# Second gate of an expert layer moved onto the rows of each expert pair; order of VectorE's work in a pair changed

### What does this kernel compute?

```python
def hier_moe(h, w_rg, w_re, w_gate, w_up, w_down):
    ...            # gates (B, L, N_EXPERTS): a group by top 1, two experts in it by top 2
    a = jax.nn.silu(h @ w_gate) * (h @ w_up)
    a = (a.reshape(B, L, N_EXPERTS, D_EXPERT) * gates[..., None].astype(a.dtype)).reshape(B, L, N_EXPERTS * D_EXPERT)
    return a @ w_down
...
        h = modulate(rmsnorm(x, p['g_ffn'][l]), sh2, sc2)
        x = x + g2 * hier_moe(h, p['w_rg'][l], p['w_re'][l], p['w_e_gate'][l], p['w_e_up'][l], p['w_e_down'][l])
```

### Which lines change?

g2 no longer multiplies the sums. For each layer a matrix of gates by row (128 rows of a pair by 1024 features: 56 prompt rows and 8 sample rows, twice) is built once: VectorE writes it feature by feature (gate_cols), TensorE transposes it in eight transposes, ScalarE copies it to SBUF (row_gate). VectorE multiplies both halves of Y by it on the way to SBUF; ScalarE's copy of the first half goes. An addition is then one instruction on 264 columns. In a pair, the additions follow gate times up directly, and the copies of sorted rows (take_windows) follow the additions. The squares behind the last pair wait for the emptied bank of their columns.

```diff
--- before.py
+++ after.py
@@ -240,6 +240,8 @@
                 for i in range(2):
                     t.add(("spread", l, i), (X0, X1)[i])
                 t.add(("sample_gates", l), X2)
+                for i in range(2):
+                    t.add(("row_gate", l, i), (M, X2)[i])
             else:
                 for k in range(4):
                     t.add(("sum", l, p - 1, k), 4 + k)
@@ -426,7 +428,10 @@
         y_sb = me.take(D)
         sq_at = me.at
         h_tok = me.take(TC, D)
+        gate_cols = h_tok.rearrange("p c n -> p (c n)")[:, 0:D].rearrange("p (k e n) -> p k e n", k=KT, e=2)
+        me.take(KT * T - TC * D)
         pick = me.take(TC, PICKS)
+        row_gate = pick.rearrange("p c n -> p (c n)")
         keys = me.take(2 * TP)
         gates = me.take(2 * TP)
         match = me.take(2 * TP)
@@ -534,6 +539,7 @@
         chosen_ready = sem("chosen_ready")
         pick_ready = sem("pick_ready")
         gates_ready = sem("gates_ready")
+        gate_cols_ready = sem("gate_cols_ready")
         match_ready = sem("match_ready")
         far_known = sem("far_known")
         windows_ready = sem("windows_ready")
@@ -1150,6 +1156,16 @@
                         mm(ps[:, 0:PAIRS], c_("spread", NS)[:, e * P:(e + 1) * P], by_pair[:, e, :], e == 0, e == 1,
                            full if e else None)
 
+                def gates_by_row():
+
+                    pe.wait_ge(gate_cols_ready, l + 1)
+                    for i in range(2):
+                        ps, full = begin(("row_gate", l, i))
+                        for k in range(4):
+                            ins = nc.tensor.transpose(ps[:, k * P:(k + 1) * P],
+                                                      gate_cols[:, 4 * i + k].rearrange("p e n -> p (e n)"), ident)
+                        ins.then_inc(full, 1)
+
                 def add_rows(p, ks):
 
                     if ks[0] == 0:
@@ -1174,6 +1190,7 @@
                                    j * k == 3, full if j * k * e == 3 else None)
                     if p == 0:
                         spread_routes()
+                        gates_by_row()
                     else:
                         add_rows(p - 1, range(0, 4))
                     ps, full = begin(("aT", l, p))
@@ -1435,7 +1452,10 @@
                     copy(mrow[:, (MODS[g][2] + i) % 2, :], ps[:, 0:256]).then_inc(free(("row", g, i)), 1)
 
             def square_pair(r, i, sq):
-                act.wait_ge(x_pair, 4 * (r - 1) + i + 1)
+                if r % 2 == 0 and i < 3:
+                    moved(act, ("sum", r // 2 - 1, PAIRS - 1, 2 * i + 1))
+                else:
+                    act.wait_ge(x_pair, (0, 4, 5, 9)[r - 1] + (i if r % 2 else 0) + 1)
                 pair = slice(2 * i, 2 * i + 2)
                 nc.scalar.activation(sq[:, pair, :], x[:, pair, :], ACT.Square).then_inc(sq_pair, 1)
 
@@ -1575,10 +1595,11 @@
                     if p == 0:
                         ps = result(act, ("spread", l, 1))
                         copy(gates, ps[:]).then_inc(free(("spread", l, 1)), 1)
+                        for i in range(2):
+                            ps = result(act, ("row_gate", l, i))
+                            copy(row_gate[:, i * 512:(i + 1) * 512], ps[:]).then_inc(free(("row_gate", l, i)), 1)
                     ps = result(act, ("aT", l, p))
                     copy(aff_T, ps[:, 0:2 * P].rearrange("p (m n) -> p m n", m=2)).then_inc(free(("aT", l, p)), 1)
-                    ps = result(act, ("Y", l, p, 0))
-                    copy(y_sb[:, 0:512], ps[:]).then_inc(free(("Y", l, p, 0)), 1)
                 for i in range(3):
                     square_pair(2 + 2 * l, i, sq_last)
                 with act.If(further(act, l) > 0):
@@ -2080,40 +2101,25 @@
                 gate = mod[l][:, 8 * GT2:8 * GT2 + 8, :]
 
                 def add_rows(p):
+                    if p:
+                        moved(dve, ("sum", l, p - 1, KT - 1))
                     for k in range(KT):
                         ps = result(dve, ("sum", l, p, k))
-                        step(tt(ms[:, k, :], ps[:, TP:T], gate[:, k, 1:NC], ALU.mult))
-                        stt(x[:, k, 0:TP], ps[:, 0:TP], gate[:, k, 0:1], x[:, k, 0:TP], ALU.mult, ALU.add) \
-                            .then_inc(free(("sum", l, p, k)), 1)
-                    wait()
-                    step(tt(x[:, :, TP:T], x[:, :, TP:T], ms[:], ALU.add))
-
-                def add_last_rows(p):
-                    for k in range(KT):
-                        ps = result(dve, ("sum", l, p, k))
-                        step(tt(ms[:, k, :], ps[:, TP:T], gate[:, k, 1:NC], ALU.mult))
-                        stt(x[:, k, 0:TP], ps[:, 0:TP], gate[:, k, 0:1], x[:, k, 0:TP], ALU.mult, ALU.add) \
-                            .then_inc(free(("sum", l, p, k)), 1)
-                        if k % 2:
-                            pair = slice(k - 1, k + 1)
-                            wait()
-                            ins = tt(x[:, pair, TP:T], x[:, pair, TP:T], ms[:, pair, :], ALU.add)
-                            if k < KT - 1:
-                                ins.then_inc(x_pair, 1)
-                            else:
-                                step(ins)
+                        tt(x[:, k, :], x[:, k, :], ps[:, 0:T], ALU.add).then_inc(free(("sum", l, p, k)), 1)
 
                 wait()
                 for k in range(KT):
                     moved(dve, ("sorted", l, k))
                 for p in range(2):
                     take_windows(p)
+                for e in range(2):
+                    nc.vector.tensor_copy(gate_cols[:, :, e, 0:WR], bc(gate[:, :, 0:1], [P, KT, WR]))
+                    ins = nc.vector.tensor_copy(gate_cols[:, :, e, WR:ROWS], gate[:, :, 1:NC])
+                ins.then_inc(gate_cols_ready, 1)
                 for p in range(PAIRS):
                     ps = result(dve, ("GU", l, p))
                     dve.wait_ge(silu_ready, PAIRS * l + p + 1)
                     tt(aff, ps[:, FF:2 * FF], act_g, ALU.mult).then_inc(free(("GU", l, p)), 1)
-                    if p + 2 < PAIRS:
-                        take_windows(p + 2)
                     if p == 0:
                         ps = result(dve, ("spread", l, 0))
                         nc.vector.tensor_copy(keys, ps[:]).then_inc(free(("spread", l, 0)), 1)
@@ -2124,17 +2130,23 @@
                         moved(dve, ("sample_gates", l))
                     else:
                         add_rows(p - 1)
+                    if p + 2 < PAIRS:
+                        take_windows(p + 2)
                     match_rows(p % 2, c_("rowkey")[:, p:p + 1], sg[:, p:p + 1], own_steps, match_ready)
-                    ps = result(dve, ("Y", l, p, 1))
-                    nc.vector.tensor_copy(y_sb[:, 512:D], ps[:]).then_inc(free(("Y", l, p, 1)), 1)
-                add_last_rows(PAIRS - 1)
+                    for i in range(2):
+                        if p == 0:
+                            moved(dve, ("row_gate", l, i))
+                        ps = result(dve, ("Y", l, p, i))
+                        half = slice(i * 512, (i + 1) * 512)
+                        tt(y_sb[:, half], ps[:], row_gate[:, half], ALU.mult).then_inc(free(("Y", l, p, i)), 1)
+                add_rows(PAIRS - 1)
                 with dve.If(further(dve, l) > 0):
                     for k in range(4, KT):
                         moved(dve, ("sum", l, PAIRS - 1, k))
                     dve.wait_ge(sq_pair, 4 * (1 + 2 * l) + 3)
                     far_own = Steps(dve, far_steps[l])
                     with dve.Fori(0, FAR) as i:
-                        far_own.enter(i, 2 + KT + 1)
+                        far_own.enter(i, 2)
                         for e in range(2):
                             start = start_of(ds(i * 2 + (NE + e), 1))
                             nc.vector.tensor_copy(xw[:, 0, :, ROWS * e:ROWS * e + WR], x_sorted[:, :, ds(start, WR)])
@@ -2147,15 +2159,13 @@
                             .then_inc(far_moved[l], 1)
                         dve.wait_ge(far_product[l], i * 5 + 4)
                         for n in range(2):
-                            ins = nc.vector.tensor_copy(y_sb[:, n * 512:(n + 1) * 512], bank[2 + n][:])
+                            half = slice(n * 512, (n + 1) * 512)
+                            ins = tt(y_sb[:, half], bank[2 + n][:], row_gate[:, half], ALU.mult)
                         ins.then_inc(far_moved[l], 1)
                         dve.wait_ge(far_product[l], i * 5 + 5)
                         for k in range(KT):
-                            far_own.step(tt(ms[:, k, :], bank[k][:, TP:T], gate[:, k, 1:NC], ALU.mult))
-                            ins = stt(x[:, k, 0:TP], bank[k][:, 0:TP], gate[:, k, 0:1], x[:, k, 0:TP], ALU.mult, ALU.add)
-                        far_own.step(ins)
-                        far_own.wait()
-                        tt(x[:, :, TP:T], x[:, :, TP:T], ms[:], ALU.add).then_inc(far_moved[l], 1)
```

(2 more changed lines are left out.)

### What does the profiler show before the change?

How to read it: one execution, slowest core, us unless ns; L and a number is a source line. 1 busy time by engine, 2 the same in 40 slices (tenths; PEclk the granted TensorE clock), 3 DMA queues, 4 the chain that set the end, 5 groups by cost and what they waited for, 6 DMA issues and landing times.

```text
span 1318.7 us, 19551 instructions
## 1 busy us (share of the span) xinstructions
PE 1200.2 (91%) x6966; PEld 702.5 (53%) x6966; DVE 468.9 (36%) x1486; ACT 232.8 (18%) x478; POOL 136.6 (10%) x262
## 2 busy tenths in 40 slices
PE   6999988899999899999999998987788899999997
PEld 3786654578786443433446765653366443444443
DVE  1233445541004544444445010033312534444444
ACT  2001215522003210000003110033212310000002
POOL 3331111210000100000000032223300000000000
PEclk8999999999999999999998999988788899999999
DMA  9945575785837999999999689999946389999991
GB/s 361 394 169 224 212 267 188 247 300 175 335 128 273 393 384 410 399 401 404 410 412 371 245 353 413 356 346 386 359 184 236 128 366 420 418 420 419 420 419 51
DMA packets 74948, 421.79 MB, mean 320 GB/s; under 512 B 9432, under 2 KB 10728, under 8 KB 36464
## 3 DMA queue, kind: packets, MB, share of 16 engines
q1 hardware_dynamic: 44064, 315.12, 59.7%
q0 software_dynamic: 29728, 101.20, 20.7%
q10 hardware_dynamic: 1072, 4.31, 0.8%
HBM read 398.43 MB, written 22.14 MB: 319 GB/s over the span
## 4 chain that ended last, share of the span: by engine, by line
PE 74%; DMA 10%; DVE 6%; issue 4%; ACT 3%; DVEq 1%; POOLq 1%; POOL 0%; ACTq 0%; SPq 0%
PE bank L795 71%; DMA ring<-wstream 5%; DMA arena<-kcache 3%; DMA arena<-vcache 2%; PE bank L852 2%; DVE arena L2070 1%; DVEq L2065 1%; DVE x L2086 1%; ACT arena L1574 1%; DVE arena L2114 1%; ACT arena L1424 1%; DVE arena L1775 1%; DMA x<-x_in 0%; POOLq L721 0%; POOL arena L724 0%
## 5 line engine op out<-in xcount | busy, mean ns | idle before, releaser
L795 PE MATMUL bank<-arena 128*32 128x256 f32 (+10 forms) x2304 | 370.5, 447 | 61.5 <-DVE x L2086 20.0
L795 PE MATMUL bank<-ring,arena 128*64 128x512 f32 (+2 forms) x1568 | 320.8, 553 | 12.2 <-issue 5.8
L795 PEld LDWEIGHTS bank<-arena 128*32 128x32 f32 (+5 forms) x2304 | 186.1, 145 | 232.3 <-issue 131.1
L795 PEld LDWEIGHTS bank<-ring,arena 128*64 128x64 f32 (+2 forms) x1568 | 118.8, 138 | 197.7 <-issue 174.9
L1424 ACT ACTIVATE arena<-bank 128x256 f32<-128x256 f32 (+4 forms) x179 | 84.5, 477 | 551.2 <-PE bank L795 471.4
L795 PE MATMUL bank<-h,ring 128*128 128x264 f32 x640 | 148.1, 392 | 0.5 <-DMA ring<-wstream 0.5
L795 PEld LDWEIGHTS bank<-h,ring 128*128 128x128 f32 x640 | 122.9, 193 | 23.2 <-issue 1.9
L795 PE MATMUL bank<-arena,ring 128*128 128x264 f32 x512 | 121.8, 397 | 2.1 <-DMA ring<-wstream 1.4
L2086 DVE SCALAR_TENSOR_TENSOR x<-bank,mod,x 128x256 f32<-128x256 f32 x240 | 111.7, 474 | 0.0
L795 PEld LDWEIGHTS bank<-arena,ring 128*128 128x128 f32 x512 | 99.0, 195 | 22.0 <-issue 3.9
L2114 DVE TENSOR_TENSOR arena<-bank,arena 128x256 f32<-128x256 f32 x32 | 13.6, 424 | 213.6 <-ACT arena L1574 213.6
(11 more groups left out here) (256 smaller groups left out, 775.5 us busy)
## 6 DMA issues: line engine op xcount, KB each, us to landing
ring<-wstream SPq DMA_DIRECT2D x260, 1024.0 KB, 9.4
arena<-wstream SPq DMA_DIRECT2D x36, 1024.0 KB, 14.1
arena<-kcache POOLq DMA_DIRECT2D x64, 512.0 KB, 7.8
arena<-vcache POOLq DMA_DIRECT2D x64, 512.0 KB, 6.9
arena<-state POOLq DMA_DIRECT2D x28, 512.0 KB, 5.8
ss_out<-arena POOLq DMA_DIRECT2D x28, 512.0 KB, 6.2
xn<-state POOLq DMA_DIRECT2D x4, 512.0 KB, 6.4
ss_out<-xn POOLq DMA_DIRECT2D x4, 512.0 KB, 7.6
```

Source lines behind the costliest of these rows:

```text
L795: ins = nc.tensor.matmul(out, w, rhs, start=start, stop=stop, skip_group_check=True)
```

### How fast was the old version?

| | |
|---|---|
| profiled execution | 1320.32 us, span 1318.7 us |
| TensorE busy | 1200.2 us, 91% |
| VectorE busy | 468.9 us, 36% |
| ScalarE busy | 232.8 us, 18% |
| moved by DMA | 421.79 MB, mean 320 GB/s |
| chain that ended last | TensorE 74%, DMA 10%, VectorE 6% |
| idle of TensorE's matmuls from the arena, all | 61.5 us, of it 20.0 behind L2086 |

### What did the forecast say?

TensorE was taken to set the pace of the expert pairs, with the weight stream limiting the gain. Terms 4 + 11 - 4, and 1 from the shorter tail, gave 12 us less: 1310 us, range 1303 to 1319.

### What happened to the run time?

Run time went down by 1.2%.

The changed kernel takes 1308.82 us, median of eleven runs (1303.51 to 1317.92), against 1324.42 us for the kernel before in the same comparison: a ratio of 0.9883, 95% interval 0.9848 to 0.9919, or 15.5 us less (10.7 to 20.1).

A forecast was written before the change was run, and what follows sets the result against it.

The forecast's parts named there:

- the rest of the change is off the path: In a pair: one-instruction additions, no small product with sample gates, and the expert output's copy on VectorE delay nothing.
- the 0.74 us of idle time: TensorE's wait ahead of each pair's fifth row-sum matmul should vanish: 15 pairs in each of two layers, 22 us at most.
- 4 of 11 us: First layer's stage: the weight stream, busy 0.99 at 400 GB/s, lets only 4 of the 11 us through.
- Ahead of TensorE: Second layer's stage: the weight stream, at 419 GB/s, runs ahead of TensorE and ends well before it.
- the 11 us nearly whole: Second layer's stage: the gain of 11 us from the vanished wait should come nearly whole.
- The head: Start of each layer: eight transposes (1.5 us) and two copies ahead of the first pair's transposed rows, 2 us a layer, 4 in all.
- VectorE's second half of Y: ScalarE's copy of half the expert output moves to VectorE at no cost: the output is wanted some 7 us later.
- the tail: A shorter tail gains 1 us.

### Why the prediction held, and what its terms measured

The prediction was 1310 us (1303 to 1319): an idle time of TensorE goes because the additions move ahead of the window copies, the weight stream takes part of the gain back, the rest of the change is off the path. Measured were 1308.82 us against 1324.42, a ratio of 0.9883 (0.9848 to 0.9919). The mechanism held. The sizes of its terms did not, and the total is near because the two largest errors cancel.

**The main cause is the order of VectorE's work in a pair.** The four banks of the second set of sums come free only as VectorE adds the first set to x. Before, two window copies stood ahead of the additions, the first addition began 1.87 us behind the start of the gate-times-up product, and TensorE waited 0.74 us in 13 of the 16 pairs of a layer. With the order alone changed, the gate left where it was, the kernel took 1309.06 us (ratio 0.9876, 0.9820 to 0.9932), within these intervals as much off as the whole change. With the whole change but the window copies back in front it took 1320.13 us, ratio 0.9998 (0.9969 to 1.0028). The moved gate and the one-instruction additions are worth no measurable time by themselves: in the trace 0.18 us a pair, 15.49 to 15.31 us from one aT to the next, of which the gate matrix at the head takes back about 1 us a layer.

**The wait cost more than its idle time says, in fewer pairs.** The prediction counted the 0.74 us of idle time that the profile shows ahead of the fifth sum, in 15 pairs a layer: 22 us in all, and a period from aT to aT of 14.75 us. Where weights are not short the period is 14.43 instead of 15.49: the wait was worth 1.06 us. From the start of aT to the start of the fifth sum it was 1.12 us and is 0.22, so 0.90 went there, and the second four sums had also run at VectorE's pace, 2.03 us instead of 1.87. The trace of before had this number in it. The last two pairs of a layer copy no windows, and the first has no sums behind its aT, so 13 pairs wait and not 15:

```profile
1281.25 0.38 PE L1182 MATMUL bank<-cst,arena 128*128 128x128 f32 x2
1281.47 5.53 PE L795 MATMUL bank<-arena 128*128 128x264 f32 x24
...
1295.68 0.38 PE L1182 MATMUL bank<-cst,arena 128*128 128x128 f32 x2
1295.90 1.95 PE L795 MATMUL bank<-arena 128*128 128x264 f32 x8
```

In these TensorE rows of the last two pairs of the kernel before (columns: start us, us, engine, line, operation) the sums follow aT after 0.22 us, and aT to aT is 14.43 us. A pair that lacks the suspected step prices the step better than the idle time does. With half the bytes of the expert weights left out of both kernels, so that weights are not short, the stages of the two layers (first aT to last) took 459.0 us before and 431.2 after: the change is worth 27.8 us there, not 22.

**The stream took back twice what was expected, and in both layers.** The prediction gave the first layer 4 of 11 us, because its DMA engines were already busy 0.99 of the time at 400 GB/s, and the second layer all 11: 7 us for the stream. Measured are gains of 5.7 and 8.1 us, 13.8 of the 27.8: 14.0 us for the stream, 8.2 in the first layer and 5.8 in the second. In the first layer the stream rose from 400 to 420 GB/s once TensorE asked for more: a share of 0.99 was not yet the most it gives. At 420 GB/s a pair's 6.29 MB take 14.98 us, and 14.97 is the period that the trace shows. In the second layer the stream's lead on TensorE lasted only through five pairs at 14.43 us; then this layer too ran at 14.96. "Ahead of TensorE" was right and "the 11 us nearly whole" was too much, since the lead was never sized. With half the bytes left out, every pair behind the first took 14.43 us in both layers and the changed kernel 1297.49 us: by its stages the stream costs it 9.9 and 5.8 us, 15.7 together. The kernel before, with the same half left out, kept its 15.49 us a pair and its 0.75 us wait; the stream was all but free there, 1.7 us.

The Trainium skill, "DMA: Bandwidth & Descriptors", section "Bandwidth", gives 425 GB/s for a single 16 MB load into SBUF (issued from GpSimd; here SyncE issues loads of 1 MB), and 435 GB/s as what the ports carry. This case's trace agrees that it ends near there: 420 and 419 GB/s in 90 us of the two stages at a DMA share of 1.01, and in the 40 equal slices of a span, 33 us each, no run went above 421; so none shows the 435.

**The head was counted too high.** Four us were set for building the gate matrix twice. The trace shows 0.93 us more ahead of the first pair's aT in a layer and 0.27 us more behind it (this part is already in the stages' 5.7 and 8.1): 2.4 us in all. The eight transposes took 1.09 us, not the estimated 1.5, and ScalarE's two copies ran mostly behind the transposes.

**Nothing was lost to VectorE's second half of Y.** Both halves are now multiplied there in 1.28 us. In a pair of the changed kernel's first layer that was done at 566.2 us of the span, and the matmuls that read it began at 572.7, 6.5 us later, and TensorE has no wait on them anywhere in the stages.

The sum by the trace is 12.3 us: 5.7 and 8.1 in the stages, 1.9 lost ahead of the first pairs, 0.4 from the end. The forecast sum was 12, from 4, 11, -4 and 1. That the totals agree is luck: the wait was counted 5.8 us too low and the stream 7.0 us too low, which cancel but for 1.2; the head's cost was counted 2.1 too high and the gain from the tail 0.6 too high.

### To carry to other kernels

Where two sets of results share the same buffers, the engine that empties them belongs directly behind the point where the producer comes back for them; work that nobody waits for soon (here copies for the pair after next) goes behind. Price a wait by a neighbour that lacks it, not by the idle time alone, and count the steps that have it. Before counting a gain in full, divide the bytes of a step by the highest rate that the stream shows anywhere (6.29 MB by 420 GB/s here), and size the lead that it has: it covers the first few steps and no more.

### What did the runs show of the hardware?

The DMA rate of a stage with engines at a share of 0.99 still rose, from 400 to 420 GB/s, when the consumer got faster; with the window copies put back in the changed kernel, the same stretch read a share of 1.01 at 408 GB/s. So a share near 1 did not mean that the stream gave all it could. With half the bytes the share read 0.67 at 218 GB/s, where half of 420 would be 0.5; but there a slot's rows are packets of 4 KB instead of 8, as many of them as before (24576 more packets under 8 KB than in the changed kernel, 128 for each of 192 slots), so this figure says nothing of the share at one packet size.

Where the stream holds the pairs of the changed kernel, most periods from aT to aT are 14.95 to 14.98 us, but four of 22 are 15.93 or 15.94, with the DMA at 418 to 421 GB/s, as over the others. With half the bytes there are none of them. Each of the four holds one packet of the queue that the profile calls q14 instruction, and none of the periods of 14.95 to 14.98 us does; the DMA view of one of the four (columns: queue, kind, packets, MB, share of the 16 engines):

```profile
q1 hardware_dynamic: 911, 6.63, 100.7%
q8 instruction: 1, 0.02, 0.4%
q14 instruction: 1, 0.01, 0.1%
```

With the order alone changed, one of three such periods has no such packet, so it is not shown to be the cause. What makes them was not tried and stays open.

The granted clock over the same work differed from profile to profile: over the stretch ahead of the first layer's pairs it was 1.00 in the kernel before, 0.96 in the changed kernel with the window copies put back, and 0.80 in the changed kernel, with the full stream and with half of it. With the full stream this took 9 us more than in the kernel before; from 430 to 443 us the clock was 0.51, nearly throughout the lower of its two levels (1.2 GHz instead of 2.4). TensorE had been busy 28.0 of the 30 us ahead of the fall, as long as in the kernel before, where it did not fall; the reason stays open. A gain of 12 us can hide behind that in a pair of spans; stages compared at equal clock show it.
